# Conformer convolution: one summing instruction per tile, taps divided anew between VectorE and ScalarE, and one row of u stored elsewhere

## The edit

In the convolution the 31 products of a tile are summed by one `tensor_reduce` that reads them with the tap innermost, in place of four halving additions and a last one. ScalarE makes 10 of the 31 products of tiles 0 and 4 and 1 of tile 2 (21 more), adds the bias with tap 0, and interleaves the taps with the sigmoids in a new order. VectorE adds the taps of tile 1 ahead of `gate_values(5)`.

In layer 0 one row of u moves from ring slot 3 to a buffer of its own. The slots of the v, z and gate_u units are dealt anew, and units v2 and v3 wait for an earlier group.

```diff
-EARLY_SLOTS = [...] + [0] + [1, 0] * (KT // 2) + [1, 0, 2, 1] + [0, 2, 3, 1] + [0, 2, 3, 1]
-LATE_SLOTS = [0, 2, 3, 1, 4, 5]
+EARLY_SLOTS = [...] + [0] + [1, 0] * (KT // 2) + [1, 0, 2, 3] + [1, 0, 2, 3] + [1, 0, 2, 3]
+LATE_SLOTS = [1, 0, 2, 3, 4, 5]
-LEFT_BY = {UNIT_NO["v", 2]: ("X", KT - 1, 0), UNIT_NO["z", 2]: ("v", 3, 2)}
+LEFT_BY = {UNIT_NO["v", 2]: ("X", KT - 1, 1), UNIT_NO["v", 3]: ("X", KT - 1, 1)}
-ROWS_IN = ([...] + [("zt", 0), ("ring", KT), ("prod", KT)],
+ROWS_IN = ([...] + [("zt", 0), ("own", 0), ("prod", KT)],
...
-BY_ACT = (1, 3, 5)
+TAPS_BY_ACT = {0: 10, 1: CW, 2: 1, 3: CW, 4: 10, 5: CW}
...
+    row_of_own = sb("row_of_own", [P, SEG])
...
             def products(t, t0, t1):                                   # ScalarE
                 act.wait_ge(read_by["dve"], READ["pa", t][1])
-                if TAPS_IN[t] == TAPS_IN[1] and t > 1:
-                    act.wait_ge(S["c_ready"], ADDED.index(1) + 1)
+                if t > 1:
+                    act.wait_ge(S["c_ready"], ADDED.index({2: 0, 3: 0, 4: 2, 5: 1}[t]) + 1)
                 for tap in range(t0, t1):
-                    ins = act.activation(taps[...][:, tap, :], ap[:, t, tap:tap + P], ACT.Identity, scale=...)
-                if t1 == CW:
+                    bias = col("b_dw", t) if tap == 0 else 0.0
+                    ins = act.activation(taps[...][:, tap, :], ap[:, t, tap:tap + P], ACT.Identity, scale=..., bias=bias)
+                if t1 == TAPS_BY_ACT[t]:
                     ins.then_inc(S["tile_by_act"], 1)
             sigmoid(0)
+            products(0, 0, 10)
             sigmoid(1)
-            products(1, 0, 8)
+            products(1, 0, 13)
             sigmoid(2)
-            products(1, 8, 19)
+            products(1, 13, 27)
             sigmoid(3)
-            products(1, 19, CW)
+            products(2, 0, 1)
+            products(1, 27, CW)
+            products(3, 0, 8)
             sigmoid(4)
-            products(3, 0, 10)
+            products(3, 8, 22)
             sigmoid(5)
-            products(3, 10, 21)
+            products(3, 22, CW)
+            products(4, 0, 7)
             sigmoid(6)
-            products(3, 21, CW)
+            products(4, 7, 10)
+            products(5, 0, 5)
             sigmoid(7)
-            products(5, 0, CW)
+            products(5, 5, CW)
...
             def products(t):                                           # VectorE
-                windows = ... [[1, CW], [1, P]]
+                t0 = TAPS_BY_ACT[t]
+                windows = ... [[1, CW - t0], [1, P]]                   # from tap t0 on
-                steps.mark(dve.tensor_tensor(taps[TAPS_IN[t]][:, :, :], windows, weights_, ALU.mult))
+                steps.mark(dve.tensor_tensor(taps[TAPS_IN[t]][:, t0:, :], windows, weights_, ALU.mult))
             def add_taps(t):
-                ...
-                steps.mark(dve.tensor_tensor(p[:, 0:15, :], p[:, 0:15, :], p[:, 16:31, :], ALU.add))
-                for n in (8, 4, 2):
-                    steps.settle()
-                    steps.mark(dve.tensor_tensor(p[:, 0:n, :], p[:, 0:n, :], p[:, n:2 * n, :], ALU.add))
-                steps.settle()
-                dve.scalar_tensor_tensor(out=cT[:, t, :], in0=p[:, 0, :], scalar=col("b_dw", t), in1=p[:, 1, :], ...)
+                dve.wait_ge(S["tile_by_act"], ACT_ENDS.index(t) + 1)
+                steps.settle()
+                dve.tensor_reduce(cT[:, t, :], taps[...][:, :, :].rearrange("p k c -> p c k"), AxisListType.X, ALU.add)
...
             gate_values(4)
+            add_taps(1)
             gate_values(5)
-            add_taps(1)
             products(4)
```

More of the change, by code:

```diff
@@ L172 @@
 FREE_U = UNIT_NO["out", 0]
-EARLY_SLOTS = [j % RING0 for j in range(KT)] + [0] + [1, 0] * (KT // 2) + [1, 0, 2, 1] + [0, 2, 3, 1] + [0, 2, 3, 1]
-LATE_SLOTS = [0, 2, 3, 1, 4, 5]
+EARLY_SLOTS = [j % RING0 for j in range(KT)] + [0] + [1, 0] * (KT // 2) + [1, 0, 2, 3] + [1, 0, 2, 3] + [1, 0, 2, 3]
+LATE_SLOTS = [1, 0, 2, 3, 4, 5]
 assert len(EARLY_SLOTS) == FREE_U
@@ L186 @@
     _of[_s] = _u
-LEFT_BY = {UNIT_NO["v", 2]: ("X", KT - 1, 0), UNIT_NO["z", 2]: ("v", 3, 2)}
-ROWS_IN = ([("arena", k) for k in range(3)] + [("adar", k) for k in range(2)] + [("zt", 0), ("ring", KT), ("prod", KT)],
+LEFT_BY = {UNIT_NO["v", 2]: ("X", KT - 1, 1), UNIT_NO["v", 3]: ("X", KT - 1, 1)}
+ROWS_IN = ([("arena", k) for k in range(3)] + [("adar", k) for k in range(2)] + [("zt", 0), ("own", 0), ("prod", KT)],
            [("ring", k) for k in range(KT)], [("prod", k) for k in range(KT)])
@@ L379, in build_program @@
     ring_parts = part("ring_parts", [P, RING0, UNIT], "ring")
-    rows = {"ring": part("ring_rows", [P, KT + 1, SEG], "ring", 2 * UNIT), "prod": part("prod_rows", [P, KT + 1, SEG], "prod"),
+    rows = {"ring": part("ring_rows", [P, KT, SEG], "ring", 2 * UNIT), "own": part("own_row", [P, 1, SEG], "row_of_own"), "prod": part("prod_rows", [P, KT + 1, SEG], "prod"),
             "arena": part("arena_rows", [P, 3, SEG], "arena"), "adar": part("adar_rows", [P, 2, SEG], "adar", 2 * D),
@@ L1269, in products @@
                 act.wait_ge(read_by["dve"], READ["pa", t][1])
-                if TAPS_IN[t] == TAPS_IN[1] and t > 1:
-                    act.wait_ge(S["c_ready"], ADDED.index(1) + 1)
+                if t > 1:
+                    act.wait_ge(S["c_ready"], ADDED.index({2: 0, 3: 0, 4: 2, 5: 1}[t]) + 1)
                 for tap in range(t0, t1):
-                    ins = act.activation(taps[TAPS_IN[t]][:, tap, :], ap[:, t, tap:tap + P], ACT.Identity, scale=col("w_dw", tap * KT + t))
-                if t1 == CW:
+                    bias = col("b_dw", t) if tap == 0 else 0.0
+                    ins = act.activation(taps[TAPS_IN[t]][:, tap, :], ap[:, t, tap:tap + P], ACT.Identity, scale=col("w_dw", tap * KT + t), bias=bias)
+                if t1 == TAPS_BY_ACT[t]:
                     ins.then_inc(S["tile_by_act"], 1)
             sigmoid(0)
+            products(0, 0, 10)
             sigmoid(1)
-            products(1, 0, 8)
+            products(1, 0, 13)
             sigmoid(2)
-            products(1, 8, 19)
+            products(1, 13, 27)
             sigmoid(3)
-            products(1, 19, CW)
+            products(2, 0, 1)
+            products(1, 27, CW)
+            products(3, 0, 8)
             sigmoid(4)
-            products(3, 0, 10)
+            products(3, 8, 22)
             sigmoid(5)
-            products(3, 10, 21)
+            products(3, 22, CW)
+            products(4, 0, 7)
             sigmoid(6)
-            products(3, 21, CW)
+            products(4, 7, 10)
+            products(5, 0, 5)
             sigmoid(7)
-            products(5, 0, CW)
+            products(5, 5, CW)
             for i, t in enumerate(DIAG_TILES):
@@ L1714, in products @@
                 dve.wait_ge(read_by["dve"], READ["pa", t][1])
[L1715 to L1718, removed]
-                steps.mark(dve.tensor_tensor(taps[TAPS_IN[t]][:, :, :], windows, weights_, ALU.mult))
+                t0 = TAPS_BY_ACT[t]
+                src = ap[:, t, t0:t0 + P]
+                windows = bass.AP(src.tensor, src.offset, [list(src.ap[0]), [1, CW - t0], [1, P]])
+                first = PAR["w_dw"] + t0 * KT + t
+                weights_ = par[:, first:first + (CW - 1 - t0) * KT + 1:KT].unsqueeze(2).to_broadcast([P, CW - t0, P])
+                steps.mark(dve.tensor_tensor(taps[TAPS_IN[t]][:, t0:, :], windows, weights_, ALU.mult))
+            ACT_ENDS = (0, 2, 1, 3, 4, 5)
             def add_taps(t):
-                if t in BY_ACT:
-                    dve.wait_ge(S["tile_by_act"], BY_ACT.index(t) + 1)
-                p = taps[TAPS_IN[t]]
+                dve.wait_ge(S["tile_by_act"], ACT_ENDS.index(t) + 1)
                 steps.settle()
-                steps.mark(dve.tensor_tensor(p[:, 0:15, :], p[:, 0:15, :], p[:, 16:31, :], ALU.add))
-                for n in (8, 4, 2):
-                    steps.settle()
-                    steps.mark(dve.tensor_tensor(p[:, 0:n, :], p[:, 0:n, :], p[:, n:2 * n, :], ALU.add))
-                steps.settle()
-                dve.scalar_tensor_tensor(out=cT[:, t, :], in0=p[:, 0, :], scalar=col("b_dw", t), in1=p[:, 1, :], op0=ALU.add, op1=ALU.add).then_inc(S["c_ready"], 1)
+                dve.tensor_reduce(cT[:, t, :], taps[TAPS_IN[t]][:, :, :].rearrange("p k c -> p c k"), mybir.AxisListType.X, ALU.add).then_inc(S["c_ready"], 1)
             dve.wait_ge(S["ada_used"], N_ADA - N_ADA0 - MODS_END)
```

## The computation

```python
# layer 0, the mixer
proj = u @ w_in
z, xbc, dt_raw, uv = jnp.split(proj, [o1, o2, o3], axis=-1)
...
y = y * silu(z)
gate_u, v = jnp.split(jax.nn.gelu(uv), 2, axis=-1)
v = layernorm(v, sg_ln_g, sg_ln_b)
...
# layer 1, the Conformer convolution; w_dw has 31 taps
a = u @ w_pw1 + b_pw1
a = a[..., :CONF_WIDTH] * jax.nn.sigmoid(a[..., CONF_WIDTH:])
a = dwconv_centred(a, w_dw, b_dw)
a = jax.nn.silu(layernorm(a, ln_g, ln_b))
return a @ w_pw2 + b_pw2
```

## Baseline

| | us |
|---|---|
| median of 3 runs | 727.96 |
| lowest and highest | 727.69, 729.33 |
| the profiled execution | 731.63 |
| its span, slowest core | 729.7 |
| PE busy | 678.8 (93%) |
| DVE busy | 463.5 (64%) |
| ACT busy | 355.8 (49%) |
| mean DMA rate over the span | 235 GB/s |

### Profiler output for the unedited kernel

One profiled execution on the slowest core, in us unless ns is written; L12 is line 12 of the kernel. 1 busy time (PEld: TensorE's weight loads), 2 busy tenths in 40 slices (PEclk: granted clock), 3 DMA queues, 4 the chain that ended last, 5 costly groups with the idle time before them and its releaser, 6 DMA issues.

```text
span 729.7 us, 12346 instructions; the slowest of 8 cores (721.0 to 729.7 us)
## 1 busy us (share of the span) xinstructions
PE 678.8 (93%) x4407; PEld 607.4 (83%) x4407; DVE 463.5 (64%) x724; ACT 355.8 (49%) x652; POOL 56.1 (8%) x92
## 2 busy tenths in 40 slices
PE   0789999999999989979999999999999799899996
PEld 0344678998898979979999999999999798788885
DVE  2544789868998798526433444322219997788885
ACT  4535755865566487114302111370036837577762
POOL 0000000011111100100011111100000000022000
PEclk9999999999999999989999999999999999999999
DMA  8996102267756666699899999999996607799980
GB/s 228 302 336 186 35 2 65 66 147 169 164 162 162 192 203 201 185 308 318 295 322 340 321 335 336 341 323 337 339 329 234 229 30 222 255 334 344 344 318 29
DMA packets 34794, 171.26 MB, mean 235 GB/s; under 512 B 3728, under 2 KB 7984, under 8 KB 21168
## 3 DMA queue, kind: packets, MB, share of 16 engines
q1 hardware_dynamic: 22736, 126.30, 54.4%
q0 software_dynamic: 11520, 41.95, 18.7%
q10 hardware_dynamic: 480, 2.24, 1.2%
HBM read 169.93 MB, written 0.54 MB: 234 GB/s over the span
## 4 chain that ended last, share of the span: by engine, by line
PE 59%; DVE 15%; issue 10%; DMA 10%; ACT 4%; SPq 1%; DVEq 0%; ACTq 0%; POOLq 0%
PE PS L831 9%; PE PS L818 9%; PE PS L851 6%; PE PS L864 6%; DMA ring<-units 6%; PE PS L793 5%; DMA adar<-ada 4%; PE PS L741 4%; DVE arena L1484 4%; PE PS L724 4%; PE PS L593 3%; PE PS L577 2%; PE PS L912 2%; DVE adar L1330 2%; DVE xw L1510 2%
## 5 line engine op out<-in xcount | busy, mean ns | idle before, releaser
L1330 DVE SCALAR_TENSOR_TENSOR adar<-adar,csil 128x1024 f32<-128x1024 f32 x66 | 80.3, 1219 | 27.7 <-DMA adar<-ada 27.6
L503 POOL DMA_DIRECT2D adar<-ada x66 | 35.0, 530 | 523.3 <-DVE adar L1330 454.9
L1484 DVE SCALAR_TENSOR_TENSOR arena<-arena,few_s 128x1152 f32<-128x1152 f32 (+1 forms) x88 | 69.2, 849 | 2.3 <-ACT arena L1026 1.7
L608 PE MATMUL PS<-u_low,ring_parts 128*128 128x450 f32 x192 | 70.3, 366 | 0.0
L1663 DVE SCALAR_TENSOR_TENSOR sm<-PS,mod,sm 128x158 f32<-128x158 f32 (+1 forms) x32 | 11.0, 364 | 74.2 <-PE PS L831 45.4
L1214 ACT ACTIVATE wd<-sm 128x158 f32<-128x158 f32 (+1 forms) x32 | 9.6, 320 | 93.9 <-DVE sm L1663 93.9
L831 PE MATMUL PS<-big,ring 128*128 128x158 f32 x384 | 52.3, 297 | 0.0
L1774 DVE TENSOR_TENSOR w_lo<-ring,w_hi 128x2048 fp32r<-128x2048 f32 x20 | 45.8, 2292 | 9.6 <-ACT w_hi L1229 9.5
L831 PEld LDWEIGHTS PS<-big,ring 128*128 128x128 f32 x384 | 51.9, 189 | 0.0
L1229 ACT ACTIVATE w_hi<-ring 128x2048 fp32r<-128x2048 f32 x20 | 38.4, 1920 | 11.4 <-PE PS L864 6.4
L741 PE MATMUL PS<-arena,ring 128*128 128x158 f32 x256 | 37.7, 311 | 3.8 <-DMA ring<-units 3.8
(11 more groups left out here) (305 smaller groups left out, 1576.6 us busy)
## 6 DMA issues: line engine op xcount, KB each, us to landing
ring<-units SPq DMA_DIRECT2D x77, 1024.0 KB, 11.0
adar<-ada POOLq DMA_DIRECT2D x66, 512.0 KB, 7.1
big<-units SPq DMA_DIRECT2D x28, 1024.0 KB, 10.6
prod<-ada POOLq DMA_DIRECT2D x14, 512.0 KB, 16.8
big<-xT SPq DMA_DIRECT2D x8, 675.0 KB, 13.1
ring<-units SPq DMA_DIRECT2D x8, 512.0 KB, 4.8
abc<-acsD SPq DMA_DIRECT2D x8, 316.0 KB, 7.1
prod<-wb SPq DMA_DIRECT2D x2, 512.0 KB, 27.8
```

Of the source, the lines that this page charges most:

```text
L503: pool.dma_start(dst, ada[n]).then_inc(full, 16)
L608: pe.matmul(PS[:, b, 0:SEG], w_high[:, k, :], low, start=False, stop=False)
L1330: dve.scalar_tensor_tensor(out=w, in0=w, scalar=1.0, in1=csil[:, :], op0=ALU.mult, op1=ALU.mult, accum_out=mod[:, t:t + 1]).then_inc(S["ad ...
L1484: ins = dve.scalar_tensor_tensor(out=dst, in0=src, scalar=w, in1=dst, op0=ALU.mult, op1=ALU.add)
```

## On the chip

The edit cost 0.92% of the run time.

| | before | after |
|---|---|---|
| median, us | 728.81 | 737.01 |
| undisturbed executions, us | 727.69, 727.96, 728.81, 729.33 | 733.31, 735.23, 737.01 |
| the profiled execution, us | 731.63 | 733.31 |
| its cores, lowest to highest span | 721.0 to 729.7 | 722.9 to 731.5 |
| DVE busy, us | 463.5 | 473.3 |

The medians are of five executions each. The ratio after to before is 1.0092, 95% interval 1.0057 to 1.0128: the kernel became about 7 us slower.

The account below looks back on a forecast made before the run. The prediction took VectorE to bound the convolution and TensorE's wait for unit z2 to bound the z stage: 728.0 - 4.8 - 4.5 = 718.7 us, range 714.5 to 724.5.

Parts of the forecast that it names:

- at the rate of that product: Convolution, VectorE: reducing a tile's 3968 elements takes 4.3 us, like its products, about 1 us less for each sum.
- The path through VectorE: Convolution: VectorE is the bound; TensorE finishes the projection and idles 3.77 us until VectorE has made tile 6's gate values.
- its idle time there: Convolution, TensorE before the diagonal matmuls: tile 6's gate values come at 577.3, right behind the projection, 3.4 us sooner.
- the last sum: Convolution, VectorE: its last sum ends near 591.5 instead of 597.05.
- The convolution was to gain 4.8 us: Convolution: faster sums and fewer products on VectorE gain 3.4 to 5.5 us, say 4.8.
- the strongest way to end slower: Convolution: reading taps 512 bytes apart halves VectorE's rate, five sums at 8.5 us, about 733 us; chance of slower 0.07.
- The clock: Convolution, TensorE: with no idle time the granted clock should not dip, worth up to 1.5 us.
- The taps moved to ScalarE: Convolution: 21 of 93 products given away save VectorE 2.9 us; ScalarE carries more taps, 0.30 us each, ahead of sigmoids.
- The z stage: z stage: z2 loads behind v2, 13 us earlier; of 6.2 us lateness 4.5 is gained, as gate_u units may come late.

## Afterwards

### Why the prediction was wrong

**The main cause.** The kernel became slower (735.2 us against 728.4 in the median of undisturbed executions, ratio 1.0092) because the single reduction reads the 31 taps of an output 512 bytes apart, and VectorE then needs 1.76 ns an element: 7.0 us a tile, where the five halving additions took 5.3 us. With the additions put back, and all else of the change kept, the kernel took 722.0 us, 13 us less. With the products laid out so that the reduction reads neighbours, it took 4.28 us for the same 3968 elements; the kernel then took 731.5 us, as the products were written with a step in turn.

**The step that failed.** The prediction priced the reduction at 4.3 us, "at the rate of that product", a VectorE instruction over just as many elements. The product walks along neighbouring elements; the reduction walks across them. The path through VectorE was right and this term was mis-sized, by 2.7 us six times over. Three of the reductions lie ahead of the gate values of tile 6, for which TensorE waits: its idle time there was forecast at nearly nothing and measured 6.52 us, in place of 3.77 before. All six lie ahead of the last sum, which came 62.8 us after the first projection matmul of the stage (600.25 - 537.45) in place of 54.75 (597.05 - 542.30), where 49.2 was forecast. Against the kernel before, six sums at 7.0 us in place of 5.26 add 10.5 us, and the products given to ScalarE take off 2.8; that is 7.7 of the 8.05 us by which the last sum came later. The convolution was to gain 4.8 us and lost 8.6.

The prediction had named this very mechanism as the strongest way to end slower, at 8.5 us a sum and 733 us in all, and then gave slower only 7 chances in 100. That this total came near the measured one is in part luck, as its sizes were off: a sum took 7.0 us and not 8.5, there were six and not five, and the last came 8.05 us later and not 10. Nothing in the profile before bore on a strided read of this size: its only `tensor_reduce` covers 128x16 elements in 174 ns, too few to show a rate. A term that no row prices, in six instructions on the bounding engine, wanted a far larger chance.

The Trainium skill, page "SBUF — State Buffer", section "Door 1: The DMA port swizzle", states that SBUF has 16-byte lines, and that an access which crosses to a new line pays a penalty, so that fp32 data may be strided for free by four elements at most. The runs agree as far as they go, though none tried so small a step: with every element in another line, the read cost 1.76 ns an element in place of 1.08, and a write with a step of 124 bytes 1.86 ns. The Trainium skill, page "VectorE: DVE Perf Modes", section "The perf-mode tier table", puts `tensor_reduce` in the same lowest mode as an fp32 `tensor_tensor`; with neighbouring elements the runs agree, 4.28 us against 4.29 us for the product of 3968.

**The clock.** Right in kind: without idle time TensorE's clock should hold. With 1.41 us of idle time in front, the 110 diagonal matmuls took 12.52 us at full granted clock; with 3.77 us, 14.15 at a granted clock of 0.79 in the first 8 us; with 6.52 us, 15.43 at 0.61. The 1.3 us that this row grew are no part of the loss, though: behind it TensorE still waited 2.99 us for the last reduction (3.0 to 4.5 us over the eight cores), where in the kernel before it did not wait at all, so here VectorE alone set the end. What the clock did cost lies behind that wait, in the norm: 5.5 us in the median core in place of 4.85. On one core its 16 summing matmuls took 3.10 us at a granted clock of 0.59, on another 1.95 us at 1.00.

**The taps moved to ScalarE.** Right. With the additions back the gate values of tile 6 came 2.4 us sooner than before (27.4 us after the start of the third projection tile, against 29.8) and the convolution took 3.05 us less. So the order and the division of the taps, which no run separates, are worth 3 us as long as a sum costs 5.2 us.

**The z stage.** Right in mechanism, a little too large. Unit z2 no longer waits for v3, and the stall of 3.8 us in the middle of z is gone in the profile after. Forecast was a gain of 4.5 us; the two profiles say 4.4 (42.65 to 38.25 us). Over all kernels tried it is 3.2: 41.9 us in the median of 16 cores with the old slots, 38.7 us in that of 48 with the new. DMA is saturated there (a share of 1.01 from 324 to 331 us, before and after), and a gate_u unit is now late on some cores. The slowest core of the changed kernel's profile was one of them: it waited 5.39 us for a gate_u unit that took 20.2 us to land, and its z and gate_u took 44.1 us, where the slowest core before took 43.3; it had nothing of the gain. With the slots and the row of u changed alone, the slowest core of an undisturbed die took 2.5 us less (give or take 1.5). How much of that is the slots and how much the row was not separated.

**The sum.** By stages, -3.2 to -4.4 and +8.6 make +4.2 to +5.4 us. By the two parts measured alone, -2.5 (give or take 1.5) for slots and row and +8.0 (give or take 2.5) for the convolution's part make +5.5. Measured were 6.7 us by the ratio, 4.2 to 9.3 by its interval. So the parts add up, within the noise, and leave no rest that needs a cause of its own.

### What to carry to other kernels

Before five instructions become one, price the one by the order in which it walks memory and not by its element count. A reduction over an axis that isn't innermost reads with a large step; transposing the storage only moves the step to whoever writes it (here 16.3 us won in the reductions, 7.1 us lost in the products), while a halving tree touches neighbours throughout and can win although it reads and writes more, in more instructions. And put a part of a change that gains (here the slots and the taps' division) under its own measurement, as one bad term can hide it: without the reduction this change ends at 722 us.

### What was not expected of the hardware

- VectorE reads fp32 with a step of 512 bytes at 1.76 ns an element (7.0 us for 3968) and at 1.08 ns without a step (4.28 us); it writes with a step of 124 bytes at 1.86 ns (7.16 us for 3840, 4.16 without). The costs are alike, though the steps are not.
- ScalarE's single tap products hardly noticed the 124-byte step of their writes: 114 of them kept it busy for 36.0 us in place of 34.9, 0.32 and 0.31 us a tap. One by itself took 510 ns from start to end in place of 396, but they overlap.
- Whether VectorE ran beside a busy ScalarE made no difference to the reduction: 6.97 to 7.07 us with it, 13.86 us for the last two together, which ran after ScalarE's taps were done.
